# Output projections in 512-column units, with eight slots for split weights

**Profile.** One profiled execution on the slowest core, in us unless ns is written; L12 is line 12 of the kernel. 1 busy time (PEld: TensorE's weight loads), 2 busy tenths in 40 slices (PEclk: granted clock), 3 DMA queues, 4 the chain that ended last, 5 costly groups with the idle time before them and its releaser, 6 DMA issues.

```text
span 1413.9 us, 21998 instructions
## 1 busy us (share of the span) xinstructions
PE 1402.5 (99%) x8095; PEld 1194.9 (85%) x8095; DVE 989.0 (70%) x1730; ACT 664.3 (47%) x1115; POOL 101.5 (7%) x128
## 2 busy tenths in 40 slices
PE   9999999999999999999999999999999999999999
PEld 8888888798887888887878777899888988888878
DVE  6787788764667676666666677667556678777892
ACT  6343434353555565656565666554333433443440
POOL 2112221100000000000000000000000012122120
DMA  6322222244222222222222221413334132322211
GB/s 187 90 62 77 71 60 80 59 126 117 75 75 76 75 75 75 74 74 74 74 75 75 75 73 33 130 52 105 90 90 116 51 88 61 89 65 74 85 46 60
DMA packets 211685, 113.42 MB, mean 80 GB/s; under 512 B 3743, under 2 KB 209889, under 8 KB 211602
## 3 DMA queue, kind: packets, MB, share of 16 engines
q1 hardware_dynamic: 211202, 112.02, 27.6%
q0 software_dynamic: 400, 0.28, 0.1%
HBM read 110.18 MB, written 2.10 MB: 79 GB/s over the span
## 4 chain that ended last, share of the span: by engine, by line
PE 93%; DVE 3%; ACT 2%; issue 1%; DMA 0%; SPq 0%; ACTq 0%; DVEq 0%
PE ps L602 36%; PE ps L617 35%; PE scores L776 4%; PE scores L617 4%; PE scores L977 2%; PE ps L1008 2%; PE ps L991 2%; PE ps L957 2%; PE ps L805 1%; PE ps L631 1%; PE ps L807 1%; PE scores L794 1%; DVE op_lo L1737 1%; PE ps L816 1%; PE ps L751 0%
## 5 line engine op out<-in xcount | busy, mean ns | idle before, releaser
L617 PE MATMUL ps<-w_hi,op_hi 128*128 128x512 f32 (+1 forms) x880 | 319.9, 364 | 2.9 <-DVE op_lo L1737 1.5
L602 PE MATMUL ps<-op_hi,w_hi 128*128 128x512 f32 (+1 forms) x800 | 319.4, 399 | 0.0
L617 PE MATMUL ps<-w_lo,op_hi 128*128 128x512 f32 (+1 forms) x880 | 309.4, 352 | 0.0
L617 PE MATMUL ps<-w_hi,op_lo 128*128 128x512 f32 (+1 forms) x880 | 308.7, 351 | 0.0
L602 PE MATMUL ps<-op_lo,w_hi 128*128 128x512 f32 (+1 forms) x800 | 305.7, 382 | 0.0
L602 PE MATMUL ps<-op_hi,w_lo 128*128 128x512 f32 (+1 forms) x800 | 304.6, 381 | 0.0
L1679 DVE TENSOR_TENSOR w_lo<-raw,w_hi 128x1024 fp32r<-128x1024 f32 x200 | 239.1, 1219 | 20.4 <-ACT w_hi L1198 20.3
L1198 ACT ACTIVATE w_hi<-raw 128x1024 fp32r<-128x1024 f32 x200 | 202.7, 1051 | 37.1 <-PE ps L617 13.0
L617 PEld LDWEIGHTS ps<-w_hi,op_hi 128*128 128x128 f32 x880 | 166.6, 189 | 27.1 <-issue 6.4
L577 POOL TENSOR_TENSOR scratch<-scratch 128x256 f32<-128x256 f32 x112 | 95.0, 848 | 1266.9 <-DVE scratch L1854 951.8
L617 PEld LDWEIGHTS ps<-w_lo,op_hi 128*128 128x128 f32 x880 | 166.4, 189 | 23.1
(11 more groups left out here) (217 smaller groups left out, 1855.1 us busy)
## 6 DMA issues: line engine op xcount, KB each, us to landing
raw<-in_b_w_in SPq DMA_DIRECT2D x80, 512.0 KB, 3.8
raw<-in_a_w_in SPq DMA_DIRECT2D x64, 512.0 KB, 4.2
raw<-in_c_w_in SPq DMA_DIRECT2D x24, 512.0 KB, 4.2
raw<-in_a_w_out SPq DMA_DIRECT2D x16, 512.0 KB, 4.0
raw<-in_b_w_out SPq DMA_DIRECT2D x8, 512.0 KB, 4.0
raw<-in_c_w_out SPq DMA_DIRECT2D x8, 512.0 KB, 5.0
xt<-in_x SPq DMA_DIRECT2D x4, 512.0 KB, 6.3
y<-in_norm_w SPq DMA_DIRECT2D x3, 512.0 KB, 4.3
```

Of the source, the lines that this page charges most:

```text
L602: last = nc.tensor.matmul(bank, a, b, start=(k == 0 and p == 0), stop=(k == KT - 1 and p == 2))
L617: last = nc.tensor.matmul(bank, a, b, start=(k == 0 and p == 0), stop=(k == KT - 1 and p == 2))
```

**Old kernel.**

| what | value |
|---|---|
| median of three runs | 1415.5 us (1414.96 to 1415.71) |
| profiled execution, span | 1413.9 us |
| TensorE matmuls | 1402.5 us busy, 99% of the span, 8095 of them |
| TensorE weight loads | 1194.9 us, 85% |
| VectorE | 989.0 us, 70% |
| ScalarE | 664.3 us, 47% |
| chain that ended last | TensorE 93%, VectorE 3%, ScalarE 2% |

**Computes.**

```python
D_MODEL, SEQ, DEPTH = 1024, 512, 4

def reference(x, norm_w, ...):
    for layer in range(DEPTH):
        h = rms_norm(x, norm_w[layer])
        kind, idx = layer % 3, layer // 3
        if kind == 0:      # w_in is 1024 x 4096
            y = hgrn2_mixer(h, a_w_in[idx], lower_bounds[idx], a_o_norm_w[idx], a_w_out[idx])
        elif kind == 1:    # w_in is 1024 x 10240
            y = dilated_attention_mixer(h, b_w_in[idx], ..., b_w_out[idx])
        else:              # w_in is 1024 x 3072
            y = spatial_gating_mixer(h, c_w_in[idx], ..., c_w_out[idx])
        x = x + y          # each mixer ends in y @ w_out, 1024 x 1024
    return x
```

**Modification.** There are eight slots in two groups of four. In each group the first two hold the lower half of an output projection's columns and the last two the upper half, so the upper half of a tile can be read as one 512-column operand. The upper half is computed tile by tile, 512 columns at a time; the very last tile of the last layer stays in two units of 256 columns. Chunk 7 of an output projection is split before the units begin, and TensorE waits once, for all eight chunks. To pay for the slot in memory, `scratch` shrinks from 17072 to 15024 columns: in the attention layer `b_lse` shares memory with `b_s0`, and `b_w` and `b_t` with `b_s1`; one wait is added ahead of the log weights.

```diff
-HALF = 3
-SLOTS = 2 * HALF + 1
+HALF = 4
+SLOTS = 2 * HALF
-B_RING = (0, 1, 3, 4, 2, 5, 6, 3, 4, 2)
+B_RING = (0, 1, 4, 5, 2, 6, 7, 4, 5, 3)
-OUT_RING = (0, 1, 3, 4, 2, 5, 6, 4)
-OUT_COLUMNS = (0, 1, 2, 3, 4, 5, 7, 6)
+OUT_RING = (0, 1, 4, 5, 2, 3, 6, 7)
-NARROW = ((0, 0), (0, 1), (1, 0), (1, 1), (0, 2), (1, 2), (0, 3), (1, 3))
-OUT_UNITS = WIDE + len(NARROW)
-FINAL = tuple(WIDE + 1 + NARROW.index((1, t)) for t in range(4))
+OUT_UNITS = 2 * WIDE
+FINAL = tuple(WIDE + 1 + t for t in range(TT))
+LOWER, UPPER = 0, 2
...
-        b_w, at = carve(at, S)
-        b_t, at = carve(at, S)
+        b_g, at = carve(at, 2, S)
+        b_lse, _ = carve(at, 2, S)
         b_s0, at = carve(at, 2, 2, 256)
+        b_wt, _ = carve(at, 2, S)
         b_s1, at = carve(at, 2, 2, 256)
         b_s = (b_s0, b_s1)
+        b_w, b_t = b_wt[:, 0], b_wt[:, 1]
...
-                    w = tuple(half[:, 0:2 * HALF].rearrange("p (h s) k c -> p h s k c", h=2)[:, :, 0:2, k, :]
+                    w = tuple(half[:].rearrange("p (h s) k c -> p h s k c", h=2)[:, :, slots:slots + 2, k, :]
                               for half in (w_hi, w_lo))
...
                 wide(n, KT - 1, range(TT))
-                for u, (b, t) in enumerate(NARROW, WIDE):
-                    if t == 0:
-                        pe.wait_ge(lo_done, OUT0[n] + 6 + 2 * b)
-
+                pe.wait_ge(lo_done, OUT0[n] + OUT_CHUNKS)
+                for u, t in enumerate(range(TT), WIDE):
                     pe.wait_ge(x_new, OUT_UNITS * n + (u - WIDE + 1 if u < WIDE + 2 else u - 1))
+                    if n == layers - 1 and t == TT - 1:
+                        last_unit(n, u, t)
+                        continue
                     for k in range(KT):
-                        last = token_step(acc[u % 2][:, 0:256], (slice(2, 6, 3), slice(4, 7, 2))[b], k, t)
+                        last = token_step(acc[u % 2][:], UPPER, k, t)
                     last.then_inc(out_ready, 1)
-                    if n + 1 < layers and u in (8, 9):
-                        transpose_x(n + 1, u - 8)
+                    if n + 1 < layers and t in (1, 2):
+                        transpose_x(n + 1, t - 1)
+
+            def last_unit(n, u, t):
+
+                for part in range(2):
+                    if part:
+                        pe.wait_ge(x_new, OUT_UNITS * n + u)
+                    slots = slice(UPPER + part * HALF, UPPER + part * HALF + 2)
+                    for k in range(KT):
+                        last = token_step(acc[(u + part) % 2][:, 0:256], slots, k, t)
+                    last.then_inc(out_ready, 1)
...
             def output_chunks(n):
-                act.wait_ge(out_ready, OUT_UNITS * n + WIDE)
                 split_out(n, (7,))
                 if n + 1 < layers:
+                    act.wait_ge(out_ready, OUT_UNITS * n + WIDE)
                     split_first(n + 1, (0, 1))
...
+                for t in range(TT):
+                    add(t, wide_bank(n, t)[:], t, slice(0, S))
+                if n + 1 < layers:
+                    for c in range(2):
+                        split_lo_first(n + 1, c)
+                for t in range(TT):
+                    u = WIDE + t
+                    if n == layers - 1 and t == TT - 1:
+                        for part in range(2):
+                            add(u + part, acc[(u + part) % 2][:, 0:256], t, slice(S + part * 256, S + part * 256 + 256))
+                        continue
+                    add(u, acc[u % 2][:], t, slice(S, D))
+                    if n + 1 < layers:
                         scale(n + 1, t)
...
                         dve.wait_ge(m_done, h * B_SLOTS + B_SLOTS)
+                        dve.wait_ge(pT_ready, h * 8 + 6)
...
                 if n == 1:
                     split_lo_out(n, 6)
+                split_lo_out(n, 7)
                 residual(n)
```

More of the change, by code:

```diff
@@ L51 @@
 MASKS = P + P // 2 + QUAD_MASK * len(QUADS)
+SCRATCH = 15024
 SMALL_CONSTANTS = 10
@@ L103, in c_ring @@
     last = C_V_CHUNKS + C_UG_CHUNKS - 2
-    return pair_ring(c) if c < last else (2, 5)[c - last]
+    return pair_ring(c) if c < last else (2, 3)[c - last]
 def shape_constants():
@@ L169, in build @@
             e_hi, e_lo = e_op[:, 0], e_op[:, 1]
-        scratch = sb("scratch", [P, 17072])
+        scratch = sb("scratch", [P, SCRATCH])
         def carve(start, *shape):
             n = int(np.prod(shape))
-            assert start + n <= 17072
+            assert start + n <= SCRATCH
             v = scratch[:, start:start + n]
@@ L202, in build @@
         qk_hi, qk_lo = (w[:, 2, 0:6].rearrange("p k c -> p (k c)") for w in (w_hi, w_lo))
-        ones_sq = w_hi[:, 5, 0]
+        ones_sq = w_hi[:, HALF - 1, 0]
         a_mask = sb("a_mask", [P, MASKS], U8)
@@ L218, in build @@
         b_vf, at = carve(at, S)
-        b_g, at = carve(at, 2, S)
         b_sq, at = carve(at, S)
         b_dist, at = carve(at, 4 * P)
-        b_lse, at = carve(at, 2, S)
         b_d = b_lse[:, 0]
@@ L537, in _ @@
                                  [part * D + g * P for g in range(HEADS) for part in (0, 2)])
[L538 to L543, removed]
+                load_columns(OUT0[n], w_out, [c * P for c in range(OUT_CHUNKS)])
+            pieces = [(t, slice(0, D), FINAL[t]) for t in range(TT - 1)]
+            pieces += [(TT - 1, slice(0, 768), FINAL[-1]), (TT - 1, slice(768, D), FINAL[-1] + 1)]
+            for t, cols, units in pieces:
+                sp.wait_ge(x_new, (layers - 1) * OUT_UNITS + units)
+                sp.dma_start(out[0, t * P:(t + 1) * P, cols], xt[:, t, cols]).then_inc(s_out, 16)
+            sp.wait_ge(s_out, 16 * len(pieces))
         @block.gpsimd
@@ L661, in wide @@
                 for t in tiles:
-                    last = token_step(wide_bank(n, t)[:], None, k, t)
+                    last = token_step(wide_bank(n, t)[:], LOWER, k, t)
                     if k == KT - 1:
@@ L1115, in body @@
                             else:
-                                last = token_step(bank[:], None if v < V0_BANK else slice(3, 7), k,
+                                last = token_step(bank[:], LOWER if v < V0_BANK else slice(HALF, SLOTS), k,
                                                   v if v < TT else v - V0_BANK - 1, tiled)
@@ L1740, in residual, with add @@
             def residual(n):
[L1742 to L1747, removed]
-                    dve.wait_ge(out_ready, OUT_UNITS * n + u + 1)
[L1749 to L1760, removed]
+                def add(u, bank, t, cols):
+                    dve.wait_ge(out_ready, OUT_UNITS * n + u + 1)
+                    nc.vector.tensor_tensor(xt[:, t, cols], xt[:, t, cols], bank, ALU.add).then_inc(x_new, 1)
+                for t in range(TT):
[11 more added lines that the diff above has]
+                    if n + 1 < layers:
                         scale(n + 1, t)
@@ L1765, in residual @@
                             h_lo_parts(n + 1, t - 1)
+                        if n == 0 and t == 2:
+                            split_lo_first(1, 2)
                 if n + 1 < layers:
```

**Effect.** Run time stayed within half a per cent, up by 0.24%.

| kernel | median us | runs | range |
|---|---|---|---|
| before | 1415.5 | 13 | 1414.73 to 1416.05 |
| changed | 1418.87 | 13 | 1417.44 to 1420.33 |

The changed kernel is slower: ratio 1.0024, 95% interval 1.0017 to 1.0031, which is 3.4 us. The forecast was 1411.3 us.

What follows compares the result with a forecast made beforehand. The prediction took TensorE, busy 99% of the span, to bound the kernel through the interval between its matmuls: 1415.5 - 4.8 + 0.6 = 1411.3 us, between 1410.2 and 1412.9.

Steps and rivals of the forecast that it cites:

- The gain: Upper-half projection matmuls on TensorE: 360 pairs of 256 columns become 512-column ones, 13 ns less each, 4.8 us saved.
- the 0.6 us of waits: Waits set against the gain: 0.2 us in each of three layer transitions, for the last tile's normalisation.
- the early split of the eighth output chunk: Chunk 7 split before the first upper unit, ending near 280.6 us, before 282.1; no cost was added.
- the normalisation of the last tile: Next layer's start: a 512-column residual add, 0.27 us longer, eats nearly all of the slack; 0.2 us per transition.
- The forecast's way to a slower time: TensorE held up 0.7 us in each of eight heads and 1 us per layer, about 1420 us; chance of slower 0.03.

**Why the prediction was wrong.**

The gain was read rightly. A pair of 256-column matmuls takes 0.240 us and one of 512 columns 0.227, 360 pairs make 4.8 us, and with the late chunks out of the way the 512-column units measured 3.8 to 4.4 us faster than the same kernel with narrow ones. With the order mended at one layer end the kernel takes 1411.41 us, where 1411.3 was forecast for the change as it stands. That the two agree so closely is partly chance, since the 0.6 us of waits in the forecast stood on the wrong tiles.

The step that failed is the list of waits, 0.6 us in all, which named the early split of the eighth output chunk (put at nothing) and the normalisation of the last tile (0.2 us at each of three layer ends, from rows of the first layer's end alone). Neither did harm that counts: TensorE passes from the wide to the upper units without idle time at the first layer's end and with some 0.2 us lost at the attention layer's, and the last tile's transposes lost 0.1 us at the first layer's end (1.14 for 1.04 us) and nothing that shows at the others. What was missing is the first tile. Its transposes moved forward to stand 10.9 us (two units of 5.44) after the wide units, where they had stood 14.4 (five units of 2.88). In the same edit VectorE's splits of the next layer's first two chunks moved from behind the second and third upper adds to ahead of them all. At the end of the attention layer these chunks land at 911.5 and 913 us, since their loads go out only at 901.9 us, behind the norm weights and three constant loads, which the program holds until the layer's last features are split. The residual add of the first tile came at 915.30 in place of about 908.9, ScalarE squared the tile at 916.01, and TensorE, which stood ready at 914.06, got it at 919.80.

So the main cause of the slower time is a wait of 5.74 us of TensorE for the first normalised tile after the attention layer, and the half clock that followed it, 2.65 us: in the profiled executions 8.4 us lost against some 4.8 gained. The cause is shown from both sides. With the first tile put ahead of the two chunks on both engines, at that one layer end, the kernel takes 1411.41 us; with nothing but the two loads issued earlier it takes 1411.62; the changed kernel takes 1418.87. At the first layer's end the same order cost only 0.29 us of wait.

Of the two orders, VectorE's alone is worth 3.1 us: put back, the kernel takes 1415.78 us, and TensorE still waits 2.65 us because ScalarE splits both chunks before it squares the tile. ScalarE had the same order before the change, and there it cost nothing: TensorE asked for the tile at 919.01 and had it near 918.5. That slack of 0.5 us was in the profile before, and reading it would have pointed to the loss: transposes moved forward by over 3 us ask for a tile with 0.5 us to spare. VectorE and ScalarE could not step around the late chunk: VectorE was idle for 8.10 us, until 912.65, and for the last 4 of them the add queued behind the chunk had its operands ready (since about 908.6). The Trainium skill, "TensorE: Matmul & The Clock Gate", section "Architectural detail: the array is 16× 32×32, not 1× 128×128", says that these two engines work strictly first in, first out; the trace agrees, with those 4 us.

The forecast's way to a slower time, early splits, wider adds and one new attention wait adding up over heads and layers to about 1420 us, did not happen; that 1420 lies near the 1418.87 measured is chance. From the first layer's last transposes to the last step of the wide units at the attention layer's end, a stretch in which the shared buffers and the new wait act, the changed kernel takes 590.99 us (308.96 to 899.95) and the kernel before 591.26 (310.49 to 901.75). With narrow matmuls put back and the loads early, all other parts of the change took 1415.38 us, against 1415.53 for the kernel before. So the eighth slot, the shared attention buffers and the new wait cost nothing that shows; the early loads were not run alone in the kernel before.

**What to carry to other kernels.**

When a change shortens work on the limiting engine, everything that this engine consumes is wanted earlier: list each tile it will ask for, with the new time of asking and the time at which the tile is ready now, and look for the smallest slack. When work moves forward in an in-order queue, ask what it waits for and what stands behind it; a split that waits for a late load held up an add that was ready. Where the load has no reason to be late, try issuing it earlier: here that did as much (1411.62 us) as mending the order on both engines (1411.41).

**What the runs showed of the hardware.**

The long wait of TensorE cost more than its length. During the idle 5.74 us the granted clock fell to 1.2 GHz, the matmuls of 512 columns then started 0.43 us apart in place of 0.227 until about 925 us, and the work up to the last tile's transposes took 2.65 us longer. After the shorter wait of 2.65 us, with VectorE's order alone put back, the clock fell as well, and the same work took 17.96 us (916.99 to 934.95) in place of 16.44, 1.5 us longer. The Trainium skill, "TensorE: Matmul & The Clock Gate", section "HAM oscillation — how this bites in real kernels", tells of waits for data that send the array back to its lower clock; both traces agree, at 0.50 of full speed.

The time also scattered more where TensorE waited for a tile behind late loads: 1417.44 to 1420.33 us for the changed kernel and 1413.83 to 1417.38 with VectorE's order put back, against 1414.73 to 1416.05 before. In these two kernels the mean granted clock of single executions went with the time: 0.999 at 1417.44 and 0.997 at 1420.33 us, 1.000 at 1413.83 and 0.997 at 1417.38. In their two profiles the first chunk was taken at 911.56 and at 910.52 us after loads issued at 901.88 and 902.19; that the landing makes the scatter is not shown.
